# Serving 40 instead of 32 tokens of a retrieval layer by gathered rows, with 27 small subtractions moved to GpSimd

## What was changed

The number of sparse tokens goes from 32 to 40, so the dense part has 216 tokens. 40 does not divide 128, so there are two sets (`SETS`): tokens 96 to 127 of the last 128 with 4 partitions each in columns 0 to 31, and tokens 88 to 95 with 16 partitions each in columns 32 to 39. Each set has its own replicated rows, sum (`ACC`) and pick matrix. The row buffers are 6 instead of 8. There are 80 gathers a layer, and DVE takes one dot in each of units 13 to 28, two in 29 to 40, and two adds in each of 42 to 61. For units 1 to 27 of the pv stage the low part of `ht` is made by POOL (new signal `pool_rest`) and no longer by DVE; POOL's remainders, `ids` and gathers are now issued in one loop over the units, with `DENSE` = 6 and `DENSE_ROWS` = 8, 10, 13, 15, 17.

```diff
-FEW = 32
+FEW = 40
 NT = 256 - FEW
-SUB = P // FEW
+SETS = ((96, 32, 0), (88, 8, 32))
 NG = NT // 8
-RINGS = 8
+RINGS = 6
+EARLY = 28
...
-    HREP, ACC, PICK = 28672, 29696, 2048
-    ROWS_OF = 30720, 31744, *range(2560, 8704, 1024)
-    SLOTS, IDU, IDV, DOTS, IDF, IDC = (PICK + 128 + FEW * i for i in (0, 3, 4, 5, 6, 7))
-    DENSE, *DENSE_ROWS = (-(-x // (2 * NT)) - 1 for x in (ROWS_OF[2], *(y + 1024 for y in ROWS_OF[2:])))
+    HREP, ACC, PICK = (27648, 28672), (29696, 30720), (2048, 2176)
+    ROWS_OF = 31744, *range(2624, 2624 + 5 * 1024, 1024)
+    SLOTS, IDU, IDV, DOTS, IDF, IDC = (PICK[1] + 128 + FEW * i for i in (0, 3, 4, 5, 6, 7))
+    DENSE, *DENSE_ROWS = (-(-x // (2 * NT)) - 1 for x in (ROWS_OF[1], *(y + 1024 for y in ROWS_OF[1:])))
...
+    def rest_of(l, v):
+        return (p_rest if 0 < v < EARLY else part_lo).at(("w", l, v))
+
     def dots_due(v):
         if v < 28:
-            return 1 if v % 3 == 1 and v >= 10 else 0
-        return 0 if v > 42 else 1 if v % 4 == 0 else 2
+            return 1 if v >= 13 else 0
+        return 0 if v > 40 else 1 if v == 28 else 2
 
     def adds_due(v):
-        return 0 if v < 44 or v > 61 else 1 if v % 4 == 0 and v > 44 else 2
+        return 0 if v < 42 or v > 61 else 2
...
-                    for c in range(2):
-                        e.matmul(bank[2 + c][:, :], ag(PICK, 128), ag(ACC + c * 512, 512), start=False, stop=False,
-                                 skip_group_check=True)
-                c_unit(name, HT, (v % 2) * 2, v == 0, v == 63, lambda: on.wait_ge(*part_lo.at(("w", l, v))),
+                    for pick, acc in zip(PICK, ACC):
+                        for c in range(2):
+                            e.matmul(bank[2 + c][:, :], ag(pick, 128), ag(acc + c * 512, 512), start=False, stop=False,
+                                     skip_group_check=True)
+                c_unit(name, HT, (v % 2) * 2, v == 0, v == 63, lambda: on.wait_ge(*rest_of(l, v)),
...
             def split_weights(v):
-                if v < 64:
+                if v < 64 and not 0 < v < EARLY:
                     split(HT, (v % 2) * 2, experts(v), ("w", l, v), NT)
...
-            e.dma_start(ag(SLOTS, 3 * FEW), few_ids[l].rearrange("t (s x) -> (t s) x", s=SUB)).then_inc(*d_slots.mark(l))
-            e.dma_start(ag(HREP, 1024), few_rows[l]).then_inc(*d_rep.mark(l))
-            e.dma_start(ag(ACC, 1024), a["gpeer"][l].partition_broadcast(P)).then_inc(*d_gain.mark(l))
-            e.dma_start(ag(PICK, 128), a["pick"]).then_inc(*d_pick.mark(l))
+            for i, (_, n, o) in enumerate(SETS):
+                e.dma_start(slots[:, :, o:o + n],
+                            few_ids[l][i].rearrange("t (s w n) -> (t s) w n", s=P // n, w=3)).then_inc(*d_slots.mark(l))
+            for i in range(2):
+                e.dma_start(ag(HREP[i], 1024), few_rows[l][i]).then_inc(*d_rep.mark(l))
+            e.dma_start(ag(ACC[0], 1024), a["gpeer"][l].partition_broadcast(P)).then_inc(*d_gain.mark(l))
+            e.dma_start(ag(PICK[0], 256), a["pick"]).then_inc(*d_pick.mark(l))
...
-            e.tensor_tensor(ag(HREP, 1024), ag(HREP, 1024), ag(ACC, 1024), ALU.mult).then_inc(*p_rep.mark(l))
+            for x in HREP:
+                e.tensor_tensor(ag(x, 1024), ag(x, 1024), ag(ACC[0], 1024), ALU.mult).then_inc(*p_rep.mark(l))
...
-            on.wait_ge(*part_lo.at(("w", l, DENSE)))
-            ids(l)
-            for m in range(2 * FEW):
-                gathered(l, m)
+            asked = 0
+            for v in range(64):
+                if 0 < v + 1 < EARLY:
+                    c = (v + 1) % 2 * 2
+                    on.wait_ge(*part_hi.at(("w", l, v + 1)))
+                    e.tensor_tensor(HT.lo[:, c:c + 2, 0:NT], pair(experts(v + 1), NT),
+                                    HT.hi[:, c:c + 2, 0:NT].bitcast(F32), ALU.subtract).then_inc(
+                                        *p_rest.mark(("w", l, v + 1)))
+                if v == DENSE:
+                    ids(l)
+                    gathered(l, 0)
+                    asked = 1
+                while v > DENSE and asked < 2 * FEW and (asked >= RINGS or DENSE_ROWS[asked - 1] <= v):
+                    if asked >= RINGS and asked - RINGS >= sum(dots_due(x) + adds_due(x) for x in range(v)):
+                        break
+                    gathered(l, asked)
+                    asked += 1
```

More of the change, by code:

```diff
@@ L348, in program @@
     inv, p_add, p_keep, p_mul = (signal(x) for x in ("pool_inverse", "pool_add", "pool_keep", "pool_mul"))
-    p_lo, p_ids, p_rep, p_zero = (signal(x) for x in ("pool_lo", "pool_ids", "pool_rows", "pool_zero"))
+    p_lo, p_ids, p_rep, p_zero, p_rest = (signal(x) for x in ("pool_lo", "pool_ids", "pool_rows", "pool_zero",
+                                                              "pool_rest"))
     few = signal("dve_few")
@@ L353, in program @@
     scratch = nc.dram_tensor("xs", [2 * P, D], F32, kind="Internal").ap()
-    few_rows = [nc.dram_tensor(f"fewr{l}", [P, D], F32, kind="Internal").ap() for l in range(DEPTH)]
-    few_ids = [nc.dram_tensor(f"fewi{l}", [FEW, 3 * P], F32, kind="Internal").ap() for l in range(DEPTH)]
+    few_rows = [[nc.dram_tensor(f"fewr{l}{i}", [P, D], F32, kind="Internal").ap() for i in range(2)]
+                for l in range(DEPTH)]
+    few_ids = [[nc.dram_tensor(f"fewi{l}{i}", [n, 3 * P], F32, kind="Internal").ap()
+                for i, (_, n, _) in enumerate(SETS)] for l in range(DEPTH)]
     pooled = {first["pu", l] + u for l in range(DEPTH) for us in POOLED for u in us}
@@ L366, in fence @@
         on.wait_ge(*low_at(min(before[stage] + 1, total - 1)))
+        if stage in (("mix2", 1), "end"):
+            on.wait_ge(*p_rest.at(("w", 0 if stage != "end" else 1, EARLY - 1)))
         if stage == ("mix2", 0):
@@ L2347, in add_row @@
                 x = row(FEW + n)
-                w, acc = ag(DOTS + n, 1), ag(ACC, 1024)
-                if n == 0:
+                w, acc = ag(DOTS + n, 1), ag(ACC[n // 32], 1024)
+                if n % 32 == 0:
                     on.wait_ge(*few.at((l, "weights")))
+                    on.wait_ge(*p_rep.at(l))
                     e.tensor_scalar(acc, x, w, None, ALU.mult).then_inc(*few.mark((l, "added", n)))
@@ L2361, in sparse @@
                     rows_in[0] += 1
-                if v == 43:
+                if v == 41:
                     weights()
@@ L2614, in gathered @@
             r, n = m % RINGS, m % FEW
-            if 2 <= m < RINGS:
-                on.wait_ge(*part_lo.at(("w", l, DENSE_ROWS[m - 2])))
+            if 1 <= m < RINGS:
+                on.wait_ge(*rest_of(l, DENSE_ROWS[m - 1]))
             if m >= RINGS:
@@ L2627, in peer @@
             on.wait_ge(*took_a.at(("xn", l, 1)))
-            e.dma_start(few_rows[l].rearrange("(t s) n -> t s n", s=SUB),
-                        AG[P - FEW:P, 3072:4096].unsqueeze(1).broadcast_to([FEW, SUB, D])).then_inc(*d_few.mark(l))
+            for i, (p, n, _) in enumerate(SETS):
+                e.dma_start(few_rows[l][i].rearrange("(t s) n -> t s n", s=P // n),
+                            AG[p:p + n, 3072:4096].unsqueeze(1).broadcast_to([n, P // n, D])).then_inc(*d_few.mark(l))
             for h in range(8):
@@ L2643, in peer @@
                 o = II + 384 + w * P
-                e.dma_start(few_ids[l].rearrange("t (s w n) -> t w s n", s=SUB, w=3)[:, w],
-                            AG[P - FEW:P, o:o + P].rearrange("t (s n) -> t s n", s=SUB)).then_inc(*d_ids.mark(l))
+                for i, (p, n, _) in enumerate(SETS):
+                    e.dma_start(few_ids[l][i].rearrange("t (s w n) -> t w s n", s=P // n, w=3)[:, w],
+                                AG[p:p + n, o:o + P].rearrange("t (s n) -> t s n", s=P // n)).then_inc(*d_ids.mark(l))
             for u in POOLED[8]:
@@ L2902, in lay_out @@
         "urow": asc(v["peer_u_2"].reshape(L * P * P, D)), "gpeer": asc(v["peer_norm_2"]),
-        "pick": (P - FEW + np.arange(P)[:, None] // SUB == np.arange(P)[None, :]).astype(np.float32),
+        "pick": np.concatenate([(p + np.arange(P)[:, None] // (P // n) == np.arange(P)[None, :]).astype(np.float32)
+                                for p, n, _ in SETS], 1),
     }
```

6 lines of the change are left out of this document (3 added, 3 removed).

## What the kernel has to compute

```python
def peer_ffn(h, w_pq, sub_keys, expert_u, expert_v):
    q = (h @ w_pq).reshape(B, S, PEER_HEADS, 2, PEER_DQ // 2)
    scores = jnp.einsum('bshpd,hpkd->bshpk', q, sub_keys).astype(jnp.float32)
    top_s, top_i = lax.top_k(scores, K)
    ...
    best_s, best_pos = lax.top_k(cand_s, K)
    expert_idx = jnp.take_along_axis(cand_i, best_pos, axis=-1)
    gate = jax.nn.softmax(best_s, axis=-1).astype(h.dtype)
    ...
        u = jnp.take(expert_u, ic, axis=0)
        a = jnp.einsum('cd,chkd->chk', hc, u)
        w = gc * jax.nn.gelu(a, approximate=False)
        return jnp.einsum('chk,chkd->cd', w, jnp.take(expert_v, ic, axis=0))
```

## Where the time went without the edit

| | |
|---|---|
| median of 3 runs | 2726.0 us |
| profiled execution, and its span | 2728.07 us, 2726.3 us |
| PE busy | 2655.0 us, 97% of the span |
| DVE busy | 2169.7 us, 80% |
| ACT busy | 1371.3 us, 50% |
| POOL busy | 493.2 us, 18% |
| moved by DMA | 607.99 MB, 223 GB/s in the mean |
| pu stage, pv stage of the first layer | 1039 to 1382 us, 1382 to 1748 us |

### Its profile

One profiled execution on the slowest core, in us unless ns is written; L12 is line 12 of the kernel. 1 busy time (PEld: TensorE's weight loads), 2 busy tenths in 40 slices (PEclk: granted clock), 3 DMA queues, 4 the chain that ended last, 5 costly groups with the idle time before them and its releaser, 6 DMA issues.

```text
span 2726.3 us, 39778 instructions
## 1 busy us (share of the span) xinstructions
PE 2655.0 (97%) x16126; PEld 2314.4 (85%) x16126; DVE 2169.7 (80%) x3248; ACT 1371.3 (50%) x1632; POOL 493.2 (18%) x342
## 2 busy tenths in 40 slices
PE   7989999999999999999999999999999999999998
PEld 6778888778889788999988888897889999888886
DVE  7777887765554669999988888746599999898887
ACT  4655545644456555555443444465555554443443
POOL 0200002000014001120022166130002110131652
PEclk8999999999999999999999999999999999999999
DMA  7757875555554455665566699743556655566995
GB/s 308 270 198 272 329 270 206 199 182 200 184 209 141 139 178 186 203 215 186 186 206 239 244 363 355 258 150 125 176 170 205 213 189 186 195 241 243 343 356 203
DMA packets 95686, 607.99 MB, mean 223 GB/s; under 512 B 10864, under 2 KB 11344, under 8 KB 32272
## 3 DMA queue, kind: packets, MB, share of 16 engines
q1 hardware_dynamic: 75888, 534.86, 55.9%
q0 software_dynamic: 19616, 70.59, 6.8%
HBM read 596.92 MB, written 8.49 MB: 222 GB/s over the span
## 4 chain that ended last, share of the span: by engine, by line
PE 82%; DVE 9%; ACT 3%; issue 3%; DMA 1%; POOL 1%; SPq 0%; DVEq 0%; POOLq 0%; ACTq 0%
PE banks L495 20%; PE banks L593 11%; PE banks L595 11%; PE banks L603 11%; PE banks L502 10%; DVE wlo L1613 3%; PE banks L567 3%; PE banks L569 2%; PE banks L578 2%; ACT whi L1098 2%; PE banks L1033 2%; PE banks L537 2%; PE banks L539 1%; PE banks L549 1%; PE banks L633 1%
## 5 line engine op out<-in xcount | busy, mean ns | idle before, releaser
L1098 ACT ACTIVATE whi<-raw 128x2048 fp32r<-128x2048 f32 x438 | 839.7, 1918 | 926.7 <-issue 705.1
L1613 DVE TENSOR_TENSOR wlo<-raw,whi 128x2048 fp32r<-128x2048 f32 x438 | 1013.4, 2314 | 245.0 <-ACT whi L1098 245.0
L495 PE MATMUL banks<-ht,whi 128*128 128x448 f32 (+1 forms) x2848 | 639.4, 375 | 6.6 <-DVE big L1711 4.1
L495 PEld LDWEIGHTS banks<-ht,whi 128*128 128x128 f32 x2848 | 521.4, 188 | 68.0 <-issue 4.3
L593 PE MATMUL banks<-whi,ht 128*128 128x512 f32 x1152 | 456.7, 396 | 12.2 <-DVE ht L1701 9.2
L595 PE MATMUL banks<-whi,ht 128*128 128x512 f32 x1152 | 451.9, 392 | 0.0
L502 PEld LDWEIGHTS banks<-ht,wlo 128*128 128x128 f32 x2848 | 350.9, 191 | 8.1
L502 PE MATMUL banks<-ht,wlo 128*128 128x224 f32 (+1 forms) x2848 | 352.4, 276 | 0.0
L603 PE MATMUL banks<-wlo,ht 128*128 128x512 f32 x1152 | 287.7, 389 | 1.6 <-DVE wlo L1613 1.6
L593 PEld LDWEIGHTS banks<-whi,ht 128*128 128x128 f32 x1152 | 218.5, 190 | 58.9 <-issue 13.9
L595 PEld LDWEIGHTS banks<-whi,ht 128*128 128x128 f32 x1152 | 218.5, 190 | 45.1 <-issue 0.5
(11 more groups left out here) (310 smaller groups left out, 3654.6 us busy)
## 6 DMA issues: line engine op xcount, KB each, us to landing
raw<-in_pu SPq DMA_DIRECT2D x128, 1024.0 KB, 4.8
raw<-in_pv SPq DMA_DIRECT2D x128, 1024.0 KB, 5.1
raw<-in_win SPq DMA_DIRECT2D x52, 1024.0 KB, 4.8
big<-in_wmod SPq DMA_DIRECT2D x28, 1024.0 KB, 7.2
raw<-in_wgate SPq DMA_DIRECT2D x22, 1024.0 KB, 6.5
raw<-in_wup SPq DMA_DIRECT2D x22, 1024.0 KB, 6.7
raw<-in_wdown SPq DMA_DIRECT2D x22, 1024.0 KB, 5.1
raw<-in_wmod SPq DMA_DIRECT2D x20, 1024.0 KB, 4.9
```

What stands on the lines that cost most here:

```text
L495: m = e.matmul(wide(b + n, t), h[:, q, c[n]], x[:, q], start=q == 0, stop=False, skip_group_check=True)
L1098: e.activation(whi(j), slot[u][0], ACT.Copy).then_inc(*hi.mark(j))
L1613: e.tensor_tensor(wlo(j), slot[u][0], whi(j).bitcast(F32), ALU.subtract).then_inc(*lo.mark(j))
```

## Measured

Run time went up by 0.78%.

The kernel after takes 2747.39 us (median of 4 runs, 2744.36 to 2750.76), the kernel before beside it 2726.35 us (4 runs, 2725.33 to 2726.77). The ratio is 1.0078, with a 95% interval of 1.0066 to 1.0091: slower by 21 us. The forecast was 2736 us with a range of 2722 to 2750, and 2731 to 2742 us for the mechanism that it named, so the time lies in the wide range and above the narrow one. The profiled execution of after took 2750.76 us, its span is 2749.0 us, against 2728.07 and 2726.3 us before.

A forecast was written before the change was run, and what follows sets the result against it. PE was taken as the bound, DVE second in pu units 3 to 34. Each layer: -3.3 (PE's balance) + 7.0 (stand) + 1.5 (clock) = +5.2 us; two layers +10.4, forecast 2736 us, range 2722 to 2750.

The forecast's parts named there:

- the mechanism that it named: pv stage, each layer: PE waits at unit 8 for remainder 8, queued on POOL behind `ids`; 2731 to 2742 us.
- the stand: PE idle before pv unit 8, waiting for POOL's remainder 8: 7.0 us a layer, ends 4.2 and 11.4 us.
- the clock: PE after its wait at pv unit 8: runs at half clock for a while, costing 1.5 us each time.
- the rival in which DVE becomes the bound: pv units 13 to 27: extra dots and port collisions overload DVE, 5 us a layer more, 2746 us; chance 0.14.
- The order of POOL at unit 6: pv stage: POOL runs remainder 7, all of `ids`, the first gather, and only then remainder 8.
- The dense part: pu stage: narrower high matmuls save 0.10 us a unit, low ones nothing; 3.9 us a layer in all.
- Units 3 to 34 at DVE's pace: pu stage, while DVE chooses the experts: PE can hardly get faster alone; 1.1 us gained together.
- The pick: End of the pv stage: its matmuls double for two sets, costing PE 1.7 us a layer.
- Gates: Each half has 27 instead of 28 gate groups, saving PE 1.1 us a layer over two halves.
- POOL and DVE in each other's way: Shared SBUF port: each POOL remainder can hold DVE up about 1.1 us, more than the 0.6 us removed.
- DVE no bound in units 13 to 27: pv stage: main forecast has DVE's spare time cover the collisions; the opposing rival had 2746 us, chance 0.14.
- Transfers no bound: pv units from 29 on: two-row units stay at 5.44 us, cost 0; the opposing rival had 2742 us, chance 0.10.

The follow-up runs named there:

- the move alone: Kernel before (32 tokens, one set, 8 buffers) with only the `ht` remainders of pv units 1 to 27 moved to POOL: 2741.17 us, ratio 1.0058.

## Review

### Why the prediction was right in its kind and short in its size

Slower, and for the reason forecast: remainder 8 queued behind `ids`. The step that was mis-sized is the stand, and with it the clock. That 2747.39 us lies in the stated range is in part luck: the range was drawn up to 2750 us for the rival in which DVE becomes the bound (2746 us), and that did not happen. The number is nearest to that rival; the waits of PE decide against it. By the forecast's own steps:

- **The order of POOL at unit 6**: as forecast, in both layers.
- **The stand, 7.0 us forecast, 12.95 and 12.14 us measured, outside of the forecast's own 4.2 to 11.4 us.** Three of its terms. (1) Remainder 7, forecast 1.1 us, took 3.18 us. DVE's `wlo` ran from 1414.22 us for 2.28 us, POOL's subtraction began at 1414.31 us and ended 1.0 us after it. The forecast had seen that the two block each other, had charged DVE with it, and did not put it into its own sum for POOL. The timeline shows 3.17 us for remainder 5 and 1.12 us for 4 and 6. `DENSE` went from 5 to 6, and so one that meets `wlo` stands ahead of `ids`; in the move alone it was one that does not (1.16 us). The Trainium skill, "SBUF — State Buffer", section "Who interferes with whom", gives this blocking as a lock on a shared port that an instruction holds to its end; the row agrees, 3.18 us against 1.12 us. (2) The wait for the slots, 3.21 us, was taken as hidden, since it was hidden in the earlier trace rows. The forecast noted that the DMAs of `ids` move, but not what they now meet; `xs` going out 0.4 us before them makes 2.3 us of the 3.2 (3.21 against 0.95 us with `xs` moved; the stand itself lost 1.8 us). (3) The wait of 0.96 us before the product, for `gpeer`, which landed 11.1 us after its issue at 1420.13 us. The rest of `ids` took 0.4 us less than forecast.
- **The clock, 1.5 us for each stand forecast, 2.8 and 1.6 us measured.** At stands of 5.2 to 5.4 us it was 1.4 to 2.0 us. The price was read from a wait of 2.96 us; the long stand of layer 1 kept the clock at half for 5.7 us of the unit behind it, that of layer 2 for 3.0 us.
- **The dense part, 3.9 us a layer.** pv unit 0 starts 5.4 us earlier; 3.9 for the stage and about half of the 1.1 us for gates were forecast by then. The high matmuls lose 0.15 us a unit instead of 0.10: the straight line from 512 to 448 columns is too flat further down. The low ones lose nothing, as forecast.
- **Units 3 to 34 at DVE's pace**: as forecast. PE waits there for DVE's take (the row below), and unit 36 starts 0.9 us earlier than before, forecast 1.1.
- **The pick, 1.7 us**: 1.7 us, from +10.1 to +11.8 us in the table. **Gates**: as forecast, pv unit 26 is 0.5 us shorter.
- **POOL and DVE in each other's way.** The forecast let a remainder on POOL hold DVE up for 1.1 us, more than the 0.6 us taken off, so that the move would load DVE. This step was wrong: DVE was busy for 11 to 22 us less. In after remainders 5 and 7 began 0.1 us behind `wlo` and took 3.2 us, while `wlo` took its 2.28 us. It is mostly POOL's time that is lost, and the forecast's sum had none of it for the remainder.
- **DVE no bound in units 13 to 27**: as forecast. DVE was busy for 44.42 of 45.00 us from 1500 to 1545 us, but the unit starts slip by 0.25 us between units 12 and 20 and not further. **Transfers no bound**: as forecast. Units 42 to 61 with two gathers each took 5.44 us.

DVE's `wlo` beside remainder 7, in the timeline of after:

```profile
1414.22 2.28 DVE L1623 TENSOR_TENSOR wlo<-raw,whi 128x2048 fp32r<-128x2048 f32 x1
```

The timeline of PE in after, in the stage where DVE chooses the experts:

```profile
1123.22 3.33 PE L504 MATMUL banks<-ht,whi 128*128 128x432 f32 x16 [0.82 <-DVE big L1721]
```

And the windows of all engines in after (columns as in the earlier trace rows), the second of one unit alone, that answer the rival of the transfers:

```profile
1620.00:1710.00 90.00, 90.00 (x399) 74.51 (x398) 84.04 (x71) 39.30 (x35) 68.21 (x32) 1.00 0.99 370
...
1653.10:1658.54 5.44, 5.44 (x25) 4.50 (x24) 5.30 (x5) 2.37 (x3) 4.48 (x3) 1.00 0.98 370
```

PE is busy for all of the 90 us while 370 GB/s are moved. The Trainium skill, "SBUF — State Buffer", section "Summary: rules for kernel authors", advises to reckon with 358 GB/s for HBM; here the measurement is above it, and decides.

The size of the result follows from these. Without the stands and the slowed units, 29.8 us in the two traces, the kernel is 7.1 us faster than before in its profiled execution; 6.6 us were forecast. The forecast had 17.0 us for the stands and their clock. The 12.3 us between the forecast of 2738.5 us for the profiled execution and its 2750.76 us are these 12.8 us, less the 0.5 us that the gains are larger.

### What to carry to other kernels

Work that another engine waits for each unit must not be queued behind a block that is longer than the unit, however idle the engine is on average (POOL was busy for 24% of the span): cut the block into slices that fit between, and send its DMAs a unit ahead; here the DMAs sent ahead gave back 16.5 us and the slices 13.0 us more, which turned 21 us lost into 8 us gained. When a block moves in time, price it again at its new place: against the long operations of the engine that blocks it, and against the loads that another queue has just asked for. And the move, which took work off an engine that nobody waited for, gained nothing here even where it was done well: 2717.95 us with the remainders on POOL, 2718.55 us with them on DVE.

### What the runs showed of the hardware

- A read of 48 KB landed after 2.2 us with no load ahead of it, after 4.3 us behind 1 MB and after 6.0 us behind 2 MB of another queue. One piece or three per partition and set made 0.5 us of difference (5.5 against 6.0 us).
- A subtraction of 432 elements on POOL took 1.12 us, and 3.18 us when it began 0.1 us after a DVE subtraction of 2.28 us.
- Behind a stand the clock is not back at once. After 5.4 us of standing 3.3 us ran at 0.50, after 12.95 us 5.7 us of work, and after 12.14 us 3.0 us, with 7.8 us at 0.50 already within the first of these two stands. The two long stands of one execution cost 2.8 and 1.6 us, and what sets this is open.

```profile
1426.40:1429.70 3.30, 3.11 (x7) 0.50 0.52 158
```

That is the window of PE behind the stand of 5.41 us with the DMAs sent ahead.

- From start to start 16 matmuls of 512, 448, 440, 432 and 416 columns took 3.66, 3.27, 3.21, 3.12 and 3.10 us, those of 208 to 224 columns 1.77 to 1.79 us.
- Taking 54 subtractions of 32.2 us in all off DVE and giving them to POOL made DVE's busy time 11.1 to 21.9 us less, and cost POOL 99.0 us.
